# Hybrid layer step: key projection ahead of values, first queries with one key block, second norm's roots through memory

## The diff under test

Three things. (1) The chunk order of keys and values is swapped: k is entry 10, v entry 12; the transposes of keys (for the output) move into the projection of v, and those of values into the first gate projection. (2) For the first query block the scores, exponents, transposes, copies and values work on the block's own 128 keys alone; the special mask goes. (3) The sums of squares of the second norm are made as nine rows of 128 (a matrix with a column of ones picks the row), the roots are taken on 9 partitions, written to memory and read back as one row broadcast to all partitions, as the first norm already does with its own; the diagonal matrices, the two matmul rounds with them and ScalarE's two copies go.

```diff
-CHUNK_V, CHUNK_K, CHUNK_GATE = 8, 9, 10
+CHUNK_K, CHUNK_V, CHUNK_GATE = 8, 9, 10
-           ("v", 0), ("pool", 2), ("k", 0), ("pool", 3)])
+           ("k", 0), ("pool", 2), ("v", 0), ("pool", 3)])
+def key_blocks(n):
+    return (1,) if isinstance(n, int) and n == 0 else (0, 1)
+def first_step(s):
+    return isinstance(s, int) and s < 2
...
@@ SyncE
+            def spread_rms():
+                sp.wait_ge(root_ready, 2)
+                sp.dma_start(rms_dram[0, 0:SEQ].rearrange("(j p) -> j p", p=P), rstd_r[0:NTILE - 1, :])\
+                    .then_inc(rms_stored, 16)
+                sp.dma_start(rms_dram[:, SEQ:T], rstd_r[NTILE - 1:NTILE, 0:NSAMP]).then_inc(rms_stored, 16)
+                sp.wait_ge(rms_stored, 64)
+                sp.dma_start(rms_row[:, 0:T], rms_dram.partition_broadcast(P).rearrange("p a t -> p (a t)"))\
+                    .then_inc(rms_in, 16)
             for j in range(NFF):
                 if j + 1 < NFF:
...
                     load_gate(j + 1)
+                if j == 0:
+                    spread_rms()
@@ TensorE
-                     5: {12: (AUX_U, turn_u)}, 12: {15: (AUX_V, turn_v), 23: (AUX_VNEW, turn_new_v)}}
+                     5: {12: (AUX_U, turn_u)}, 12: {15: (AUX_K, turn_k)}}
...
-                            ins = pe.matmul(aux[:, slot * 2 * WIN:(slot + 1) * 2 * WIN], qblk[v, 2 * h + c, :],
-                                            kblk[v, :], start=True, stop=True)
+                            keys = key_blocks(n)[0] * WIN
+                            ins = pe.matmul(aux[:, slot * 2 * WIN + keys:(slot + 1) * 2 * WIN], qblk[v, 2 * h + c, :],
+                                            kblk[v, keys:2 * WIN], start=True, stop=True)
...
-                    for b in range(2):
+                    for b in (1,) if first_step(s) else (0, 1):
                         for c in range(NQ):
                             ins = pe.transpose(aux[:, (b * NQ + c) * P:(b * NQ + c + 1) * P], ...
...
-                            at_k(4, AUX_K, turn_k)
-                        at_k(8, r_s, sample_scores(kv))
+                            at_k(4, AUX_V, turn_v)
+                            at_k(8, AUX_VNEW, turn_new_v)
+                        at_k(8 if kv else 11, r_s, sample_scores(kv))
...
                     for j, rows in enumerate(TILE_ROWS):
-                        ins = pe.matmul(aux[0:rows, j:j + 1], sqsum[:, j * P:j * P + rows], ones[:, 0:1],
-                                        start=True, stop=True)
+                        ins = pe.matmul(aux[0:NTILE, 0:rows], pick[:, j, :], sqsum[:, j * P:j * P + rows],
+                                        start=(j == 0), stop=(j == NTILE - 1))
-            def spread_rms(part):
-                    for j in range(NTILE - 1) if part == 0 else [NTILE - 1]:
-                        ins = pe.matmul(aux[:, (j % 8) * P:(j % 8) * P + TILE_ROWS[j]], ones[:, :],
-                                        diag[:, j, 0:TILE_ROWS[j]], start=True, stop=True)
...
             p3(0)
             p1(2)
-            spread_rms(0)
-            spread_rms(1)
@@ ScalarE
-            act.activation(root[:, :], ssq[:, :], ACT.Sqrt).then_inc(root2, 1)
+            act.activation(root_r[0:NTILE, :], mean_r[0:NTILE, :], ACT.Sqrt).then_inc(root2, 1)
...
-            copy(rms_row[:, 0:SEQ], aux[:, 0:SEQ]).then_inc(aux_free, 1)
-            copy(rms_row[:, SEQ:T], aux[:, 0:NSAMP]).then_inc(aux_free, 1)
@@ VectorE
             dve.wait_ge(root2, 1)
-            inverse_root(P, slice(0, NTILE))
-            dve.tensor_tensor(diag[:, :, :], ident[:, :].unsqueeze(1).to_broadcast([P, NTILE, P]),
-                              rstd[:, :].unsqueeze(2).to_broadcast([P, NTILE, P]), ALU.mult).then_inc(diag_done, 1)
+            a, b, c = rstd_r[0:NTILE, :], root_r[0:NTILE, :], mean_r[0:NTILE, :]
+            link(dve.reciprocal(a, b))
+            link(dve.tensor_tensor(b, a, a, ALU.mult))
+            link(dve.tensor_tensor(b, b, c, ALU.mult))
+            link(dve.tensor_scalar(b, b, -0.5, 1.5, ALU.mult, ALU.add))
+            dve.tensor_tensor(a, a, b, ALU.mult).then_inc(root_ready, 1)
             add_c11(0)
             split_slot_lo("a11", 1)
...
                 if j == 0:
-                    dve.wait_ge(aux_free, AUX_RMS + 2)
+                    dve.wait_ge(rms_in, 32)
@@ GpSimd
             pool.wait_ge(acc_full, FILL_OUT + KD)
+            link(pool.memset(pick[:, :, :], 0.0))
+            for j in range(NTILE):
+                ins = pool.memset(pick[:, j, j:j + 1], 1.0)
+            ins.then_inc(pick_done, 1)
             pool.memset(ext[:, :, SPACED:EXT_P], 0.0)
```

More of the change, by code:

```diff
@@ L87 @@
 FILL_FFN = FILL_OUT + KD
-AUX_CONST, AUX_CONV, AUX_POOL, AUX_KC, AUX_U, AUX_V, AUX_VNEW = range(7)
-AUX_K = 8
+AUX_CONST, AUX_CONV, AUX_POOL, AUX_KC, AUX_U, AUX_K = range(6)
+AUX_V, AUX_VNEW = 7, 8
+def key_blocks(n):
+    return (1,) if isinstance(n, int) and n == 0 else (0, 1)
+def first_step(s):
+    return isinstance(s, int) and s < 2
 def aux_scores(s):
-    return {0: 7, 1: 14, 2: 20}[s] if isinstance(s, int) and s < 3 else s * 2 + 16
+    return {0: 6, 1: 14, 2: 20}[s] if isinstance(s, int) and s < 3 else s * 2 + 16
 def aux_turn(s):
@@ L104 @@
 AUX_SSQ = AUX_X
-AUX_RMS = AUX_SSQ + 1
 HALF = 272
@@ L205, in hybrid_layer @@
     rms1_dram = nc.dram_tensor("rms1_scratch", [1, T], F32).ap()
+    rms_dram = nc.dram_tensor("rms_scratch", [1, T], F32).ap()
     cstate_dram = nc.dram_tensor("cstate_scratch", [2 * NFF, CSTATE * DEC_B, P], F32).ap()
@@ L263, in hybrid_layer @@
         mask = at("mask", [P, 2 * WIN])
-        mask_first = at("mask_first", [P, 2 * WIN])
         smask = at("smask", [P, SKEYS])
@@ L379, in hybrid_layer @@
         ext = at("ext", [P, 4, EXT])
-        diag = Place(at.at, 4608)("diag", [P, NTILE, P])
+        early = Place(at.at, 4416)
+        pick = early("pick", [P, NTILE, NTILE])
+        mean_r = early("mean_r", [P, P])
+        root_r = early("root_r", [P, P])
+        rstd_r = early("rstd_r", [P, P])
         conv_gate = at("conv_gate", [P, NCONV])
@@ L448, in hybrid_layer @@
         x_sum, x_spilled = sem("x_sum"), [sem("x_spilled0"), sem("x_spilled1")]
-        root1_ready, rms1_stored, rms1_in = sem("root1_ready"), sem("rms1_stored"), sem("rms1_in")
         xt_full, acc_full, aux_full = sem("xt_full"), sem("acc_full"), sem("aux_full")
@@ L498, in hybrid_layer @@
         ao_lo_done, mix_sum, mix_lo_done = sem("ao_lo_done"), sem("mix_sum"), sem("mix_lo_done")
-        diag_done = sem("diag_done")
+        pick_done = sem("pick_done")
+        root_ready, rms_stored, rms_in = sem("root_ready"), sem("rms_stored"), sem("rms_in")
         dve_step = sem("dve_step")
@@ L597, in spread_rms1 @@
             def spread_rms1():
-                sp.wait_ge(root1_ready, 1)
+                sp.wait_ge(root_ready, 1)
                 with nc.allow_non_contiguous_dma(reason="one inverse root for each token"):
                     sp.dma_start(rms1_dram[0, 0:SEQ].rearrange("(j p) -> p j", p=P), rstd[:, 0:NTILE - 1])\
-                        .then_inc(rms1_stored, 16)
+                        .then_inc(rms_stored, 16)
                     sp.dma_start(rms1_dram[0, SEQ:T].rearrange("(j p) -> p j", p=NSAMP), rstd[0:NSAMP, NTILE - 1:NTILE])\
-                        .then_inc(rms1_stored, 16)
-                sp.wait_ge(rms1_stored, 32)
+                        .then_inc(rms_stored, 16)
+                sp.wait_ge(rms_stored, 32)
                 sp.dma_start(rms1[:, 0:T], rms1_dram.partition_broadcast(P).rearrange("p a t -> p (a t)"))\
-                    .then_inc(rms1_in, 16)
+                    .then_inc(rms_in, 16)
             def store_x(m):
@@ L961, in turn_k @@
             def turn_k():
-                pe.wait_ge(normed, 10)
+                pe.wait_ge(normed, 9)
                 pe.transpose(aux[:, 0:P], kT[:, SEQ:SEQ + WIN], ident[:, :])
@@ L966, in turn_v @@
             def turn_v():
-                pe.wait_ge(normed, 9)
+                pe.wait_ge(normed, 10)
                 for n in range(NBLK):
@@ L1036, in emit @@
                     pe.wait_ge(proj_done, s + FILL_GATE)
-                    for b in range(2):
+                    for b in key_blocks(n):
                         for kv in range(2):
@@ L1040, in emit @@
                             ins = pe.matmul(vals[half][v, :], vblk[:, b, v], probT[:, b, kv * 2 * P:(kv + 1) * 2 * P],
-                                            start=(b == 0), stop=(b == 1))
+                                            start=(b == key_blocks(n)[0]), stop=(b == 1))
                     ins.then_inc(vals_full, 1)
@@ L1179, in emit @@
                     pe.wait_ge(sq_added, KD)
+                    pe.wait_ge(pick_done, 1)
                     for j, rows in enumerate(TILE_ROWS):
-                        ins = pe.matmul(aux[0:rows, j:j + 1], sqsum[:, j * P:j * P + rows], ones[:, 0:1],
-                                        start=True, stop=True)
```

(60 more changed lines are left out.)

## What the kernel has to compute

```python
h = rmsnorm(x, g_mix)                     # first norm
z = h @ w_in
u, q, k, v, gl = jnp.split(z, SPLITS, axis=-1)
a = pool_mix(u, ...)
# attn_prompt: each 128-query block reads its own and the previous key block;
# for block 0 the previous one is zeros and is masked out
kk = jnp.concatenate([jnp.concatenate([jnp.zeros_like(kb[:, :1]), kb[:, :-1]], axis=1), kb], axis=2)
s = jnp.einsum('bnqkgd,bnskd->bnkgqs', qb, kk).astype(jnp.float32) * ATTN_SCALE
key_ok = (jnp.arange(NB)[:, None, None] * BLOCK - BLOCK + j[None]) >= 0
p = sink_softmax(s, mask, sinks)
o = jnp.einsum('bnkgqs,bnskd->bnqkgd', p, vv)
...
x = x + mixed @ w_out
h = rmsnorm(x, g_ffn)                     # second norm: one inverse root per token
up = h @ w_up                             # then causal conv, gate, w_down
```

## Baseline

| what | value |
|---|---|
| median of 3 runs | 1350.76 us |
| profiled execution: time / span | 1350.58 us / 1348.8 us |
| TensorE matmul busy | 1323.0 us (98%) |
| VectorE busy | 914.9 us (68%) |
| ScalarE busy | 573.0 us (42%) |
| chain that ended last, TensorE's share | 93% |
| granted TensorE clock, mean | 0.998 of full |
| median from issue to landing, the larger transfers | 2.8 to 4.8 us |

### One profiled run, no edit

The page is one execution under the profiler, slowest core; times in us unless marked ns, Lnnn a source line. Parts: engine busy times, 40 slices in busy tenths (PEclk is TensorE's granted clock), DMA queues, the critical chain, the costliest instruction groups (busy, mean ns, idle before and its releaser), DMA issues.

```text
span 1348.8 us, 21894 instructions
## 1 busy us (share of the span) xinstructions
PE 1323.0 (98%) x8700; PEld 1244.5 (92%) x8700; DVE 914.9 (68%) x1204; ACT 573.0 (42%) x953; POOL 119.2 (9%) x288
## 2 busy tenths in 40 slices
PE   7999999999999999998999999999999999999997
PEld 6999889999999999998999999999999988877886
DVE  3655666665666544578888888988889853545554
ACT  5221334454443113354554454544545553454432
POOL 1000200000000001221111011110111200000000
PEclk9999999999999999999999999999999999999999
DMA  9521012212125434322223132231322586557562
GB/s 292 160 76 52 19 52 81 80 64 81 64 85 168 139 113 138 138 83 63 67 79 97 49 97 66 79 97 49 97 66 79 181 265 220 168 180 252 183 208 90
DMA packets 150156, 155.65 MB, mean 115 GB/s; under 512 B 22842, under 2 KB 128790, under 8 KB 150045
## 3 DMA queue, kind: packets, MB, share of 16 engines
q1 hardware_dynamic: 150069, 154.45, 35.8%
HBM read 118.82 MB, written 36.80 MB: 115 GB/s over the span
## 4 chain that ended last, share of the span: by engine, by line
PE 93%; DVE 3%; issue 1%; ACT 1%; POOL 1%; DMA 0%; DVEq 0%; SPq 0%; ACTq 0%; POOLq 0%
PE PS L849 33%; PE PS L1216 33%; PE PS L1299 18%; PE PS L870 2%; PE PS L1015 1%; PE PS L1040 1%; PE PS L1025 1%; PE PS L1315 1%; PE PS L1312 1%; PE PS L1348 1%; PE PS L882 1%; POOL qpack L2577 1%; DVE a_lo L2132 0%; DMA xtok<-in_x_prompt_dram 0%; PE PS L990 0%
## 5 line engine op out<-in xcount | busy, mean ns | idle before, releaser
L1299 PE MATMUL PS<-dw_hi,da 128*128 128x512 f32 x704 | 219.6, 393 | 0.0
L2361 DVE TENSOR_TENSOR dw_lo<-dw_raw,dw_hi 128x1024 fp32r<-128x1024 f32 x66 | 80.8, 1225 | 119.9 <-ACT da L1420 119.8
L1299 PEld LDWEIGHTS PS<-dw_hi,da 128*128 128x128 f32 x704 | 131.3, 188 | 29.9 <-DVE ytok L2426 0.3
L1216 PE MATMUL PS<-y_lo,s_hi 128*128 128x272 f32 x528 | 151.6, 287 | 0.0
L1299 PE MATMUL PS<-dw_lo,da 128*128 128x512 f32 x352 | 137.7, 391 | 0.0
L849 PE MATMUL PS<-h_hi,up_hi 128*128 128x416 f32 (+3 forms) x576 | 130.4, 334 | 0.0
L1420 ACT ACTIVATE dw_hi<-dw_raw 128x1024 fp32r<-128x1024 f32 x66 | 70.0, 1060 | 137.0 <-DMA da_raw<-act_scratch 137.0
L849 PE MATMUL PS<-h_hi,up_lo 128*128 128x416 f32 (+3 forms) x576 | 127.6, 330 | 0.0
L849 PE MATMUL PS<-h_lo,up_hi 128*128 128x416 f32 (+3 forms) x576 | 126.7, 328 | 0.0
L1216 PE MATMUL PS<-yb_hi,a_hi 128*128 128x272 f32 x352 | 101.3, 288 | 2.9 <-DVE y_lo L2217 1.6
L1216 PE MATMUL PS<-t_hi,s_hi 128*128 128x272 f32 x352 | 101.8, 289 | 0.0
(11 more groups left out here) (312 smaller groups left out, 3131.3 us busy)
## 6 DMA issues: line engine op xcount, KB each, us to landing
dw_raw<-in_w_down_dram SPq DMA_DIRECT2D x66, 512.0 KB, 3.5
raw<-in_w_up_dram SPq DMA_DIRECT2D x44, 512.0 KB, 4.1
raw<-in_w_in_dram SPq DMA_DIRECT2D x22, 512.0 KB
act_scratch<-conv_val SPq DMA_DIRECT2D x22, 512.0 KB, 4.8
gates_scratch<-gate_st SPq DMA_DIRECT2D x16, 546.0 KB, 2.8
gates<-gates_scratch SPq DMA_DIRECT2D x16, 546.0 KB, 4.5
da_raw<-act_scratch SPq DMA_DIRECT2D x44, 192.0 KB, 3.9
x_scratch<-xsum SPq DMA_DIRECT2D x8, 544.0 KB, 3.5
```

What stands on the lines that cost most here:

```text
L1216: ins = pe.matmul(PS[:, bank, 0:HALF], w[:, k, :], f(q % 2, k), start=start and k == 0 and t == 0, stop=k == KH - 1 and t == 2, skip_group ...
L1299: ins = pe.matmul(PS[:, banks_of(j)[h], :], x, r[:, w], start=(s % NFF == 0 and t == 0), stop=(s % NFF == NFF - 1 and t == 2))
L2361: dve.tensor_tensor(dw_lo[n][:, :], dw_raw[n][:, :], dw_hi[n][:, :].bitcast(F32), ALU.subtract)
```

## Measured

Run time went down by 0.68%.

The changed kernel takes 1342.85 us (median of 4 runs, 1342.27 to 1343.83); the kernel before, run with it, 1350.85 us (median of 4, 1350.7 to 1353.56). The ratio is 0.9932, 95% interval 0.9918 to 0.9945: 8.0 us less.

What follows compares the result with a forecast made beforehand. TensorE, busy 98% of the span, was taken to bound the kernel. Gains of 2.6, 2.8 and 3.3 us summed to 8.7 us, giving 1342.1 us, range 1339.0 to 1346.0.

Steps and rivals of the forecast that it cites:

- Keys ahead of values: Before the first scores: TensorE's 2.87 us idle for the staged key block goes with keys projected earlier; 2.6 us gained.
- the moved value transposes: Behind the first scores: the value transposes may wait 0.2 to 0.4 us for the softmax's first operation.
- First queries with one key block: First 128 queries, two steps: halved score, transpose and value rounds and a lost 0.54 us wait; 2.8 us gained.
- Roots through memory: Second norm: two spreading rounds (622.75 to 626.24 us) and 1.34 us of waiting ahead go, less new costs; 3.3 us gained.
- the term for VectorE's root operations: Second norm's roots: VectorE's five root operations grow by some 0.5 us.
- the weight part behind the roots: Second norm: 1.34 us of TensorE waiting ahead of the spreading rounds, following VectorE's 1.36 us diagonal, goes.
- the two spreading rounds: Second norm: TensorE's rounds from 622.75 to 626.24 us, with a 1.11 us wait among them, all go.
- The new wait: After the roots: the next product waits about 1 us for its weight part, which would come 0.9 us earlier than before.
- The sums of squares, forecast to cost as much as before: Second norm: the new sums of squares should cost as much as the old.
- The way to a slower end: Roots' memory trip: queue held behind weight loads 10 us more stops VectorE, then TensorE; about 1354 us, slower 0.03.

## Looking back

### Why the prediction was right

The time was forecast at 1342.1 us, 8.7 us less, as a sum of three gains in TensorE's stream, and came out at 1342.85, 8.0 us less. The main cause of that is that the change takes 8.3 us of waiting and matmuls out of the stream of an engine that is busy 98% of the span, at three places, and gives nothing back later: from the second query block to the second norm, 417.74 us before and 417.85 after. Each of the three parts was also put into the kernel before by itself. The kernels that keep the wait for the keys have two groups of times, told of below. In whole times on one chip, against the lower group of the kernel before (median 1350.41 us), the key order alone gains 2.8 us, the lower group of the first block alone 3.2 (two executions only) and that of the roots alone 2.0: 8.0 together; the whole change gained 8.05 against the lower group on another chip. That the sum came out so near (8.3 us in the traces) is in part luck: two gains were larger than forecast, by 0.4 and 0.3 us, and the third smaller by 1.0.

- **Keys ahead of values, forecast 2.6 us: right, 3.0 measured.** With the new order alone the stretch from the first pooling product to the second query block's scores shrank from 94.84 to 91.87 us. The 2.87 us that TensorE stood idle for the staged keys went whole. The 0.2 to 0.4 us that the moved value transposes were expected to wait did not come; they moved almost without gain or loss (the rest, 0.1 us).
- **First queries with one key block, forecast 2.8 us: the terms right, their sum wrong, 3.14 measured** (36.51 to 33.37 us with the new order in place). The forecast's own terms, 0.35, 0.45 and 0.5 us for the score, transpose and value rounds of each of two steps and 0.54 us for a wait, make 3.14 us and not the 2.8 that it went on with; with that its total would have been 9.0 us and 1341.7. Measured, the three rounds hold TensorE 0.41, 0.43 and 0.43 us less in a step. Twice 1.27 and the 0.54 us, which are gone in the kernels with halved rounds and stay in the others, make 3.1.
- **Roots through memory, forecast 3.3 us: the mechanism right, the size too large, 2.3 measured** (738.43 to 736.14 us from the sums of squares to the end; 736.11 with this part alone). The step that failed is the term for VectorE's root operations, said to grow by 0.5 us without a row that shows one of them. They grew by 1.0, from 1.06 to 2.05 us, mostly because the reciprocal of 9 rows of 128 takes 0.93 us where that of 128 rows of 9 took 0.21. TensorE pays it in full: with the reciprocal done twice it came 0.97 us later. So of the 1.34 us that it waited for the weight part behind the roots 0.29 are gained, where the forecast had 0.84: that is 0.55 us of the 1.0 missing. Some 0.3 us more are the forecast's taking the two spreading rounds at 3.49 us, to the end of the second; from their start to that of the next product it was 3.31, and about 1.14 and not 1 us now stands in their place. A wait for ScalarE's copy of a product just before took 1.05 us instead of 0.94, and the last 0.1 us was lost later, where is open. The new wait was forecast at 1 us and is 0.98, but the trace lays it to another copy of ScalarE, done 0.1 us after VectorE's weight part, the one that the forecast named.
- **The sums of squares, forecast to cost as much as before: right.** 2.05 us with single columns, 2.03 us with 128 columns each.
- **The way to a slower end, that the trip of the roots through memory would be waited for (1354 us): it did not come.** The row of roots landed at 620.6 us and was first used at 623.79, 3.2 us later, with no idle time of VectorE before it.

What the forecast did not see: in many executions the wait for the keys seems to cost more than its 2.87 us, by the clock that falls behind it. The kernel before has two groups of times, a lower and an upper one, 1349.8 to 1351.1 and 1352.1 to 1354.2 us (6 and 15 of 21 runs). Kernels that keep the wait have two groups as well: with the first block alone 1347.14 to 1347.22 and 1349.22 to 1350.63, with the roots alone 1347.95 to 1348.6 and 1350.44 to 1351.39 us. Those in which TensorE doesn't stand idle there have only one: the key order alone (1347.3 to 1348.7, 6 runs), the whole change on one chip (1341.86 to 1342.87, 4 runs), and the old order with the wait filled by useless transposes (1350.0 to 1351.69, 11 runs).

The filled kernel's group lies 0.9 us over the lower group of the kernel before, of which 0.60 us is a later wait for ScalarE whose cause is open, so it speaks for the cause of the grouping and not for its size. A trace of the upper group, with the first block alone, shows the granted clock at 0.50 right behind the wait, which took 1.5 us of the 2.4 to 2.9 between the medians of the groups; where the rest lies isn't settled. That execution also reached the first pooling product 0.95 us later than the kernel before, but this start varies in the whole change too (97.33 and 99.28 us), which has one group. The mean granted clock that is listed for every execution points the same way: 0.996 in 33 of the 37 of the upper groups on these two chips (0.997 or 0.998 in the others), and 0.997 to 0.999 in all 19 of the lower groups and all 21 of the kernels with one group. It doesn't tell where in the execution the clock fell. By this reading the change is worth 8.0 us against executions in which the clock stays up (1350.37 to 1342.32 us) and 10.8 us against the others, and that the first comparison, of 8.0 us, came near the forecast gain is owed to the kernel before being in its lower group in three of four runs.

### What to carry to other kernels

Where one engine is busy nearly all the time, price a change stretch by stretch between marks in that engine's timeline: the gains of the three parts (3.0, 3.1 and 2.3 us) added up to the 8.3 of the whole to within 0.2 us, though medians of whole runs scatter by more. When a small vector is turned from a few elements per partition to many, price each operation at its new length from a row of the same operation and not from the average one, and look whether the busy engine waits behind it. Add the terms of a forecast up once more before going on with the sum. A wait in front of TensorE is worth removing beyond its own length if the clock can fall behind it; times in two groups are a reason to look for such a wait, and filling it with useless work is a cheap test.

### What the runs showed of the hardware

- A wait of 2.87 us on TensorE was followed by the granted clock at 0.50 for some 3.6 us (158.7 to 162.3 us) in one execution, that with the first block alone, and not in the profiled executions of two other kernels with the same wait (the kernel before, and the roots alone). What decides it isn't seen in these traces. The fall cost 1.5 us.
- In the same execution it fell once more, from about 612.7 to 616.2 us, with TensorE busy since a wait of 1.57 us that ended at 603.61. Just before, from 609.72, it ran 18 matmuls of a single column each in 2.05 us; the same 18 left the clock at 1.00 in the profiled executions of the kernel before and of those with the key order alone and with the wait filled, so that they are the cause is not shown:

```profile
612.00:614.00 2.00, 2.00 (x14) 2.00 (x13) 2.00 (x3) 0.63 (x1) 0.00 (x0) 0.70 0.90 253
614.00:616.00 2.00, 2.00 (x11) 2.00 (x11) 1.44 (x5) 1.92 (x4) 0.00 (x0) 0.50 0.01 4
```

  This fall cost nothing at the end (738.48 us from there on against 738.43): the wait for ScalarE's copy that follows, 0.94 us in the kernel before, is gone here, and the next is 1.03 instead of 1.34 us.
- VectorE's reciprocal goes by the elements of a partition: 0.18 us for 4 and 0.21 us for 9 on 128 partitions, 0.93 us for 128 on 9 partitions, where a product of two such tensors takes 0.17 us for 9 and 0.28 us for 128. By the differences over 119 elements that is 6.1 ns against 0.9 ns for one. The Trainium skill, "VectorE: DVE Perf Modes", "First, the fixed hardware budget", says that the reciprocal is an iterated division with a repeat count of 8; the traces agree in kind, with about 6.5 times the product's time for an element.
